# Second token half's high features handed over transposed, factors and weights put on by VectorE

### What is the reference?

```python
def rmsnorm(x, w):
    return x * rsqrt(mean(x * x, axis=-1, keepdims=True) + EPS) * w

def reference(x, ...):                 # x: 1 x 1024 tokens x 2048 features, f32
    hn = rmsnorm(x, norm_w)
    proj = einsum('bsd,de->bse', hn, w_in)
    q, k, v, g_attn, h, c_gate, b_gate, g_conv = split(proj)
    attn = swa_sink_attention(q, k, v, sinks, rel_bias)
    conv = short_gated_conv(h, c_gate, b_gate, conv_w, conv_b)
    mixed = concatenate([attn * silu(g_attn), conv * silu(g_conv)])
    x = x + einsum('bse,ed->bsd', mixed, w_out)
    return rmsnorm(x, final_norm_w)
```

### What does the change do?

The high features of the second 512 tokens come in transposed too, so that TensorE turns only eight slices of that half instead of sixteen. TensorE turns the norm factors of these tokens into a row (four small matmuls), ScalarE copies the row out, and VectorE multiplies each slice by its weight and that row, in steps 9 to 13. ScalarE's four scalings of the high features and its eight placements go. The weighting and second splitting of the first half's high features (`b21`, `park_hi`, `park_lo`) start six steps later, and the splitting has four buffers, at another place. The last load of weights of this kind is issued before the loop instead of in step 7.

```diff
-SCALE_HI_AT = {(6, 0): (7, 4, 5, 6)}
-TURN1_AT = {(6, 0): (0, 1, 2, 3), (6, 2): (4, 5, 6, 7), (7, 0): (8, 9), (7, 1): (10, 11, 12), (7, 2): (13, 14, 15)}
+FACTORS1_AT = (5, 3)
+TURN1_AT = {(6, 0): (0, 1, 2, 3), (6, 2): (4, 5, 6, 7)}
-PLACE1_AT = {(7, 0): (8,), (7, 1): (9, 10, 11), (7, 2): (12, 13), (7, 3): (14, 15)}
+PLACE1_AT = {(9, 0): 8, (10, 0): 9, (10, 2): 10, (11, 0): 11, (11, 2): 12, (12, 0): 13, (12, 2): 14, (13, 0): 15}
...
-B21_AT = {(9, 3): 0, (12, 3): 1, (13, 3): 2, (14, 3): 3}
-PARK_AT = {(10, 1): 0, (11, 1): 1, (13, 1): 2, (14, 1): 3, (15, 1): 4, (16, 1): 5, (17, 1): 6, (18, 1): 7}
+B21_AT = {(15, 3): 0, (16, 3): 1, (17, 3): 2, (18, 3): 3}
+PARK_AT = {(16, 1): 0, (17, 1): 1, (18, 1): 2, (19, 1): 3, (20, 1): 4, (21, 1): 5, (22, 1): 6, (23, 1): 7}
...
-        park_stage = [e[:, 3, 2 * (j % 2):2 * (j % 2) + 2, :] for j in range(HK)]
+        park_stage = [z[:, 1, 2 * (j % 4):2 * (j % 4) + 2, :] for j in range(HK)]
+        factor_row_1 = e[:, 2, 2, :]
...
+            def load_xt_1():
+
+                sp.wait_ge(x0_turned, HK)
+                for j in range(QP, HK):
+                    sp.dma_start(z[:, 1, 2 * j:2 * j + 2, :], x_t[1, :, 2 * j - HK:2 * j - HK + 2, :]
+                                 ).then_inc(z_loaded[8 + j], 16)
...
-            def scale_x_hi(t):
-                act.wait_ge(x_rstd_ready, 1 + TILES1.index(t) + 1)
-                act.activation(x_tile[t][1], x_tile[t][1], ACT.Copy, scale=x_rstd[:, t:t + 1]).then_inc(x_scaled_hi, 1)
-
-            def place_1(k):
-
-                act.wait_ge(x0_turned, HK)
-                act.wait_ge(x1_turned, k + 1)
-                act.activation(z[:, 1, k, :], banks[:, BANK1[k % 4], :], ACT.Copy, scale=norm_col[:, k:k + 1]
-                               ).then_inc(x1_placed, 1)
+            def copy_factors_1():
+                act.wait_ge(factors_turned, 2)
+                act.activation(factor_row_1, banks[:, FACTOR_BANK, :], ACT.Copy).then_inc(factors_ready, 1)
...
+            def place_1(k):
+
+                dve.wait_ge(z_loaded[8 + k // 2], 16)
+                dve.wait_ge(factors_ready, 2)
+                dve.scalar_tensor_tensor(out=z[:, 1, k, :], in0=z[:, 1, k, :], scalar=norm_col[:, k:k + 1],
+                                         in1=factor_row_1, op0=ALU.mult, op1=ALU.mult).then_inc(x1_placed, 1)
...
+            def turn_factors_1():
+
+                pe.wait_ge(x_rstd_ready, 5)
+                pe.wait_ge(x0_placed, 6)
+                for t in range(4):
+                    op = pe.matmul(banks[:, FACTOR_BANK, t * P:(t + 1) * P], x_rstd[:, 4 + t:5 + t].to_broadcast([P, P]),
+                                   ident[:, :], start=True, stop=True)
+                op.then_inc(factors_turned, 1)
```

More of the change, by code:

```diff
@@ L369, in build @@
         factors_ready = sem("factors_ready")
-        x_scaled_hi = sem("x_scaled_hi")
         x_scaled_lo = sem("x_scaled_lo")
@@ L496, in mix_count @@
         def mix_count(i):
-            return 32 if QP <= i < HK else 16
+            return 32 if i % HK >= QP else 16
         def wait_raw(engine, b, c, q):
@@ L680, in load_xt @@
             def load_xt(j):
-                sp.dma_start(z[:, 0, 2 * j:2 * j + 2, :], x_t[:, 2 * j - HK:2 * j - HK + 2, :]).then_inc(z_loaded[j], 16)
+                sp.dma_start(z[:, 0, 2 * j:2 * j + 2, :], x_t[0, :, 2 * j - HK:2 * j - HK + 2, :]).then_inc(z_loaded[j], 16)
+            def load_xt_1():
[3 more added lines that the diff above has]
+                                 ).then_inc(z_loaded[8 + j], 16)
             def load_first(k):
-                sp.dma_start(z[:, 0, k:k + 1, :], x_t[:, k - HK:k - HK + 1, :]
+                sp.dma_start(z[:, 0, k:k + 1, :], x_t[0, :, k - HK:k - HK + 1, :]
                              ).then_inc(first_loaded if k == HK else z_loaded[4], 16)
@@ L722, in _ @@
                     sp.wait_ge(squares_added, 5)
-                if j < 3:
-                    load_raw(GATES, 1, QP + j)
+                if j == 3:
+                    sp.wait_ge(x_squared, 9)
+                load_raw(GATES, 1, QP + j)
+            load_xt_1()
             for n in range(-3, STEPS):
@@ L815, in _ @@
                             load_back(0)
-                if n == 7:
-                    sp.wait_ge(x1_turned, KT)
-                    load_raw(GATES, 1, KT // 2 - 1)
                 if n + 2 < STEPS:
@@ L1051, in scale_x_lo @@
                 act.activation(x_tile[t][0], x_tile[t][0], ACT.Copy, scale=x_rstd[:, t:t + 1]).then_inc(x_scaled_lo, 1)
-            def scale_x_hi(t):
-                act.wait_ge(x_rstd_ready, 1 + TILES1.index(t) + 1)
-                act.activation(x_tile[t][1], x_tile[t][1], ACT.Copy, scale=x_rstd[:, t:t + 1]).then_inc(x_scaled_hi, 1)
-            def place_1(k):
-                act.wait_ge(x0_turned, HK)
-                act.wait_ge(x1_turned, k + 1)
-                act.activation(z[:, 1, k, :], banks[:, BANK1[k % 4], :], ACT.Copy, scale=norm_col[:, k:k + 1]
-                               ).then_inc(x1_placed, 1)
+            def copy_factors_1():
+                act.wait_ge(factors_turned, 2)
+                act.activation(factor_row_1, banks[:, FACTOR_BANK, :], ACT.Copy).then_inc(factors_ready, 1)
             def park_hi(j):
                 act.wait_ge(b21_ready, j // 2 + 1)
-                act.wait_ge(x1_turned, KT)
-                if j > 1:
-                    act.wait_ge(park_stored[j % 2], 16 * (j // 2))
+                act.wait_ge(t2_ready, QP)
+                if j >= 4:
+                    act.wait_ge(park_stored[j % 2], 16 * (j // 2 - 1))
                 act.activation(park_stage[j][:, 0, :].bitcast(F32R), z[:, 0, HK + j, :], ACT.Copy).then_inc(park_hi_ready, 1)
@@ L1086, in copy_out @@
                     elif to == 1:
-                        act.wait_ge(x1_turned, KT)
+                        act.wait_ge(x1_turned, HK)
                     elif to == 2:
                         if b == GATES:
-                            act.wait_ge(x1_turned, KT)
+                            act.wait_ge(x1_turned, HK)
+                            act.wait_ge(x1_placed, HK)
                         elif b == QKV:
@@ L1100, in copy_out @@
                         if b == GATES:
-                            act.wait_ge(park_stored[0], 16 * HK // 2)
-                            act.wait_ge(park_stored[1], 16 * HK // 2)
+                            act.wait_ge(x1_turned, HK)
                         elif b == QKV:
@@ L1290, in _ @@
                         scale_x_lo(SCALE_LO_AT[n, quarter])
[L1291 to L1294, removed]
+                    if (n, quarter) == FACTORS1_AT:
+                        copy_factors_1()
                     if (n, quarter) in PARK_AT:
@@ L1809, in _ @@
                             t1_from_turn(k)
+                        if (n, quarter) in PLACE1_AT:
+                            place_1(PLACE1_AT[n, quarter])
                         if (n, quarter) in S1_AT:
@@ L1988, in turn_x1 @@
                     pe.wait_ge(x_scaled_lo, 4)
[L1989 to L1993, removed]
+                if k == 3:
+                    pe.wait_ge(factors_ready, 2)
+                if k >= 4:
                     pe.wait_ge(t1_ready, k - 4 + 1)
@@ L1999, in turn_x1 @@
                 for t in range(4, 8):
-                    op = pe.transpose(banks[:, bank, (t - 4) * P:(t - 3) * P], x_tile[t][k // HK][:, k % HK * P:(k % HK + 1) * P],
+                    op = pe.transpose(banks[:, bank, (t - 4) * P:(t - 3) * P], x_tile[t][0][:, k * P:(k + 1) * P],
                                       ident[:, :])
@@ L2007, in wait_bank @@
                 if b == GATES and p == 5:
-                    pe.wait_ge(x1_placed, HK)
                     pe.wait_ge(t1_ready, HK)
@@ L2092, in extras @@
                     turn_factors()
+                if (n, quarter) == FACTORS1_AT:
+                    turn_factors_1()
                 for k in TURN1_AT.get((n, quarter), ()):
@@ L2195 @@
     given = {"x": _np.ascontiguousarray(x),
-             "x_t": _np.ascontiguousarray(x[0, 0:N, HK * P:].reshape(N, HK, P).transpose(2, 1, 0)),
+             "x_t": _np.ascontiguousarray(x[0, :, HK * P:].reshape(2, N, HK, P).transpose(0, 3, 2, 1)),
              "col_params": _np.ascontiguousarray(_np.concatenate(rows).T)}
```

### What did one profiled run look like?

How to read it: one execution, slowest core, us unless ns; L and a number is a source line. 1 busy time by engine, 2 the same in 40 slices (tenths; PEclk the granted TensorE clock), 3 DMA queues, 4 the chain that set the end, 5 groups by cost and what they waited for, 6 DMA issues and landing times.

```text
span 1328.3 us, 16340 instructions
## 1 busy us (share of the span) xinstructions
PE 1311.7 (99%) x5846; PEld 1082.0 (81%) x5846; DVE 943.9 (71%) x1089; ACT 681.3 (51%) x955; POOL 295.2 (22%) x215
## 2 busy tenths in 40 slices
PE   9999999999999999999999999999999999999997
PEld 7887888888888888888888788877888888888886
DVE  6899766324479569995699956899548896665376
ACT  7856432322235766766656666666623444322444
POOL 1222221000003334333333433533201121110001
PEclk9999999999999999999999999999999999999999
DMA  9779995988887999779997689877898788899778
GB/s 369 285 275 371 386 356 161 310 314 300 326 274 235 313 308 299 220 221 330 320 306 246 223 287 342 248 240 238 304 385 307 287 276 286 305 302 363 266 260 301
DMA packets 168912, 390.00 MB, mean 294 GB/s; under 512 B 79968, under 2 KB 91264, under 8 KB 147200
## 3 DMA queue, kind: packets, MB, share of 16 engines
q1 hardware_dynamic: 149296, 322.08, 70.7%
q0 software_dynamic: 18240, 62.92, 12.9%
q10 hardware_dynamic: 1296, 3.96, 0.8%
HBM read 294.18 MB, written 98.93 MB: 296 GB/s over the span
## 4 chain that ended last, share of the span: by engine, by line
PE 75%; DVE 15%; issue 6%; ACT 2%; POOL 1%; DMA 1%; DVEq 0%; POOLq 0%; ACTq 0%
PE banks L2040 72%; DVE w_ring L1375 3%; DVE raw L1473 2%; DVE x_main L1388 1%; DVE raw L1467 1%; DMA x_park<-e 1%; POOL total L912 1%; PE banks L2000 1%; DVE pt_lo L1636 1%; DVE logits L1605 1%; DVE o_mix L1644 0%; DVE probs L1614 0%; DVE raw L1485 0%; DVE total L1621 0%; DVE e L1681 0%
## 5 line engine op out<-in xcount | busy, mean ns | idle before, releaser
L2040 PE MATMUL banks<-x_main,w_ring 128*128 128x512 f32 x2352 | 547.9, 391 | 0.8 <-DVE e L1536 0.6
L2040 PEld LDWEIGHTS banks<-x_main,w_ring 128*128 128x128 f32 x2352 | 439.8, 188 | 93.6 <-issue 1.4
L991 ACT ACTIVATE w_ring<-raw 128x1024 fp32r<-128x1024 f32 x223 | 235.5, 1056 | 418.7 <-PE banks L2040 415.4
L2040 PE MATMUL banks<-x_far,w_ring 128*128 128x512 f32 x1680 | 390.9, 390 | 2.1 <-DVE e L1533 1.2
L1375 DVE TENSOR_TENSOR w_ring<-raw,w_ring 128x1024 fp32r<-128x1024 f32 x223 | 272.8, 1223 | 164.7 <-ACT w_ring L991 163.2
L2040 PEld LDWEIGHTS banks<-x_far,w_ring 128*128 128x128 f32 x1680 | 314.5, 188 | 69.2 <-ACT e L1115 1.8
L2040 PE MATMUL banks<-w_ring,x_main 128*128 128x512 f32 (+1 forms) x1020 | 230.9, 387 | 0.3 <-DVE e L1533 0.3
L2040 PEld LDWEIGHTS banks<-w_ring,x_main 128*128 128x128 f32 x1020 | 189.9, 188 | 39.6 <-DVE e L1533 0.7
L906 POOL PARTITION_ALL_REDUCE top<-logits x32 | 87.9, 2748 | 365.6 <-DVE logits L1605 365.6
L912 POOL PARTITION_ALL_REDUCE total<-probs x32 | 116.7, 3646 | 155.3 <-ACT probs L1165 155.3
L1022 ACT ACTIVATE x_main<-z 128x512 fp32r<-128x512 f32 x104 | 64.9, 624 | 116.2 <-issue 92.8
(11 more groups left out here) (169 smaller groups left out, 962.7 us busy)
## 6 DMA issues: line engine op xcount, KB each, us to landing
x_far<-x_park SPq DMA_DIRECT2D x84, 1024.0 KB, 7.1
x_main<-x_park SPq DMA_DIRECT2D x84, 1024.0 KB, 6.5
raw<-in_w_blocks_dram SPq DMA_DIRECT2D x127, 512.0 KB, 5.9
x_park<-x_main POOLq DMA_DIRECT2D x104, 512.0 KB, 5.7
q_cur<-qkv_park SPq DMA_DIRECT2D x64, 128.0 KB, 5.5
z<-mix_park SPq DMA_DIRECT2D x16, 512.0 KB, 7.6
z<-in_x_dram SPq DMA_DIRECT2D x6, 1024.0 KB, 12.7
x_park<-e POOLq DMA_DIRECT2D x8, 512.0 KB, 6.1
```

What stands on the lines that cost most here:

```text
L991: act.activation(w_ring[:, n % NW, :, 0, :], raw[:, c, k:k + 2, :], ACT.Copy).then_inc(w_hi_ready, 1)
L2040: op = pe.matmul(bank, left, right, start=(first and i == 0), stop=(kt == HK - 1 and i == 2), skip_group_check=goes_on)
```

### What were the times without the change?

| what | before |
|---|---|
| time, median of 3 runs | 1329.38 us (1329.08 to 1330.24) |
| the profiled execution's own time | 1330.21 us |
| its span | 1328.3 us |
| PE busy | 1311.7 us (99%) |
| DVE busy | 943.9 us (71%) |
| ACT busy | 681.3 us (51%) |
| granted TensorE clock | 0.999 |
| DVE busy between 80 and 92 us | 11.79 of 12.00 us |
| DVE busy between 92 and 104 us | 12.00 of 12.00 us |
| DVE busy between 104 and 116 us | 10.95 of 12.00 us |

### Faster or slower?

New time over old: 1.0021, so close to no change.

The changed kernel took 1332.58 us (median of 11 runs, 1331.07 to 1333.82) against 1329.38 us before: a ratio of 1.0021, with a 95% interval from 1.0014 to 1.0029. It is slower by 3.2 us.

The account below looks back on a forecast made before the run. TensorE, 99% busy, bounds the kernel, with VectorE nearly as full in steps 6 to 23. Of 3.1 us gained (3.6 less 0.45), VectorE passes about 0.6: likeliest 1328.8 us, range 1326.4 to 1331.2 us.

Parts of the forecast that it names:

- TensorE's gain of 3.1 us: Before step 8: TensorE would reach that step about 3.1 us earlier, of which VectorE must let the gain pass.
- What left TensorE: Step 7: the second eight turns go, 3.6 us at 0.45 us each; the factors add 0.45 us.
- one turn's worth for the factors: Four small matmuls added on TensorE for the factors, put at 0.45 us by estimate.
- What VectorE hands on: Up to step 20: 2.8 us net work against 2 to 3 us idle; only about 0.6 us of 3.1 passes.
- the sums of step 20: TensorE already waits 0.63 us for a VectorE sum; moved weighting falls just ahead, so VectorE's lateness is paid at once.
- The placements: Up to step 20 VectorE gets eight placements at 0.70 us each, 5.6 us.
- the delayed splittings: Four of the second splittings, 0.69 us each, move past step 20, taking 2.8 us from VectorE before it.
- The prediction's way to the other side: Steps 15 to 18 overfill VectorE; waits at steps 18 and 20 grow 3 us each: 1332.3 us; slower chance 0.13.

### Why was the prediction wrong?

- **The main cause of the outcome.** TensorE's gain of 3.1 us was taken back twice: 2.9 us by waits for VectorE and ScalarE up to step 20, which the prediction had in the main, and 2.9 us more by the start of step 28, the next block's first step, which it did not have. There TensorE stood for 2.69 us, because the load for that step waited for stores that the change had put off.
- **What left TensorE: the right sum, in part by luck.** Eight turns at 0.45 us less one turn's worth for the factors were put at 3.1 us; counted from step 3, TensorE reached step 8 3.1 us earlier (32.59 instead of 35.65 us). But the small matmuls for the factors took 0.81 us instead of 0.45 us, and TensorE waited a new 0.92 us for ScalarE's copy of their row. Waits in the kernel before made up for it: 0.66 us ahead of the first turns of step 6, and some 0.6 us between its later turns (four of them took 2.3 us, the four before them 1.7 us).
- **What VectorE hands on was nearly right.** The prediction was that 0.6 us of the gain would pass VectorE, with the sums of step 20 as the narrow place. By the second tile of step 20 VectorE and ScalarE had taken 2.9 us back, so about 0.2 us was left. The placements took 0.74 us each instead of 0.70 us. The wait of 0.63 us at step 20 grew to two of 2.11 us together, and 1.38 us came in steps 12 and 13, beside the placements, where the prediction named no wait.
- **The step that failed: the account stopped at step 20.** The prediction counted the delayed splittings as VectorE's work that moves out of the way, -2.8 us, and put what becomes of their results at nothing, without a reason. Each is a store of 512 KB, and the next block's first loads wait for all eight of them. The last was issued at 153.59 us instead of 127.84 us and took 14.4 us to land, so that the load for step 28 went out at 168.17 instead of 159.08 us, and TensorE stood for 2.69 us. That is the loss beyond the forecast: -3.1 + 2.9 + 2.9 = +2.7 us in the profiled executions, against 3.2 us between the medians.
- **Which half of the change causes which wait.** Moving the weighting and the splitting alone, with nothing of the handover, made the kernel 4.2 us slower (1333.86 against 1329.63 us): 3.0 us of waits at the two loads and 1.3 us more at step 20, and none in steps 12 and 13. The handover alone, with weighting and splitting at their old steps, had no wait at the loads. So the delay causes the waits at the loads and most of those at step 20, and the handover those in steps 12 and 13.
- **The delay is not the only thing that makes the change a loss.** The handover alone took 1332.26 us, 2.8 us more than the kernel before and as much as the whole change: VectorE's eight placements beside the weightings made TensorE wait 6.0 us from step 11 to step 17. And with each load of parked slices waiting only for the two that it reads, and nearly all of the weighting taken off VectorE (some 5 us), the kernel took 1329.18 us, 3.2 us less than with the weighting in place and level with the kernel before (1329.63 us). It was no better than that, although it reached step 28 2.9 us sooner than the kernel before, counted from step 3; in its trace step 29 then waited 2.61 us for its load. Behind TensorE's 3.1 us stood two further limits, VectorE and the DMA queues. In the kernel before the load for step 29 landed 1.9 us ahead of its use; had it kept its time, no more than that could have been won here, by this estimate.
- **Why the delay costs at the loads: bytes in full queues more than one wait.** The DMA queues are full from 140 to 190 us (shares of 1.02 to 1.03, 396 to 419 GB/s). When each load waited only for the two slices that it reads, the first load was early (158.60 us), but the second went out 1.8 us later than in the kernel before, took 16.4 us to land instead of 14.1 us, and step 29 waited 3.11 us; the time stayed, 1332.34 us. With 2.3 MB of the late stores written at step 8 instead, the second load took 14.0 us and both waits went. The kernel then took 1331.19 us; that this is less than 1332.34 us is not clear of noise, and the bytes written early made another wait 1.0 us longer. The Trainium skill's page "DMA: Bandwidth & Descriptors", section "Queues, rings and completion order", says that each DMA engine takes turns, packet by packet, between the queues that have work for it. By that a load shares the engines with stores issued by another engine; the landing times of 16.4 and 14.0 us agree with it, though no run here shows the single packets.
- **The rival that named the time.** The prediction's way to the other side, 1332.3 us, is close to the measured 1332.58 us, but by luck: it had waits of 3 us more each at step 18 and step 20. The wait at step 18 (0.16 us) went, those at step 20 grew by 1.5 us, and the rest came at steps 12, 13 and 28.
- **What stays open.** The account explains 2.7 us between the profiled executions from step 3 to step 28, and the medians differ by 3.2 us. The profiled one is the fastest of the 11, and the row in step 3 from which the account starts lay 1.28 us apart between two kernels that are alike up to there (28.50 us here, 29.78 us in the kernel with five slices written early). No run put a number to the rest. No run took away both VectorE's load and the late bytes, so it is not shown that the 3.1 us could be had in full.

### What carries over to other kernels?

When an operation is put off to make room, follow its output to the reader, not only its own engine: a store that moves later needs a place in the queues and an early enough landing. Look at the stretch that receives the work for every resource, the DMA share included, and at how far ahead of its use each load lands. Work taken from the busiest engine pays only as far as what stands behind it has slack: here 3.1 us taken from TensorE came back as waits.

### What did the runs show that I had not expected?

Taking the wait away did not take the time away. When each load waited only for the two slices that it reads, the first load went out 9.6 us earlier, but the second landed 1.2 us later (184.6 us, against 170.98 + 12.4 = 183.4 us), so that the wait moved one step on at no less than its size (3.11 for 2.69 us).

After such a wait the granted clock fell in one of the traces. In the kernel whose loads wait only for the slices that they read and whose weighting on VectorE is left out, it was 0.83 on average from 180 to 190 us, and 0.50, the 1.2 GHz level, from 183 to 186 us; around that stretch it was 1.00, the 2.4 GHz level. TensorE had stood for 2.61 us just before, until 181.71 us, and the 24 matmuls that followed took 7.35 instead of 5.60 us. That makes the profiled execution of this kernel (1331.08 us) a poor measure of it: the median of its ten is 1329.18 us. After the wait of 3.11 us, in the kernel that differs from it only by having the weighting, the clock stayed at 1.00 and the 24 matmuls took 5.71 us, so that the wait's length alone does not decide it in these traces.

```profile
180.00:190.00 10.00, 8.29 (x29) 0.83 0.92 373
```

```profile
183.00:184.00 1.00, 1.00 (x4) 0.50 1.11 444
184.00:185.00 1.00, 1.00 (x3) 0.50 1.08 446
185.00:186.00 1.00, 1.00 (x4) 0.50 0.96 393
```

(window, its length, PE busy, granted clock, DMA share, GB/s)
